# Two weight half chunks kept for a layer's second tile, and a v ring of four rows

## What was changed

The halves of column chunk 3 of `peer_w_q` (`KEPT`) are loaded once a layer, into places of their own, with semaphores of their own; the second tile of the layer reads them again. The four-place ring carries the other 26 half chunks of a stage. For the places: the v ring goes from six rows to four (its waits go by `RING_V`, and the gather of v row n waits for row n - 4 in place of n - 6), which gives one; and the mixer's scratch `sS, stu, oda, og` goes from its own 2048 words into the first half of the decay tensor `M` (for stage 0 into the first two rows of the u ring), which gives the other. `buckets` and the rotary scratch `rt` go elsewhere too. The second block's plan is the same. Hunks that only hand the new argument on, or replace `RING` by `RING_V`, are left out.

```diff
@@ -48,6 +48,7 @@
 NKEY = 128
 TOPK = 16
 RING = 6
+RING_V = 4
 EARLY = 4
 DIAGS = 8

...
@@ -177,6 +178,7 @@
 HALF = KD // 2 * CH
 NHALF = 4
 IN_ORDER = (4, 0, 1, 5, 2, 3)
+KEPT = (("q", 3, 1), ("q", 3, 0),)
 SUB_BLOCKS = CHUNK * NT // SUB

 DVE_AT = {
...
@@ -279,9 +281,17 @@

         w = part(2, SLOT, at=0)
         wh = part(NHALF, HALF, at=0)
-        wd = part(3, 2, D)
+        wd = part(3, 2, D, at=2 * SLOT)
         M = part(SUB_BLOCKS, SUB, SUB, at=2 * SLOT)
         assert pos[0] == 2 * SLOT + 4 * D
+
+        def mixer_parts(flat):
+
+            maps = flat[:, 0:4 * SEQ].rearrange("p (a m s) -> p a m s", a=2, m=2)
+            heads = flat[:, 5 * SEQ:7 * SEQ].rearrange("p (h n) -> p h n", h=QH)
+            return maps, flat[:, 4 * SEQ:5 * SEQ], heads, flat[:, 7 * SEQ:8 * SEQ].rearrange("p (h e) -> p h e", h=GH)
+
+        later_parts = mixer_parts(arena[:, 2 * SLOT:2 * SLOT + 8 * SEQ])
         common = pos[0]
         lamrow = part(DEPTH, 4, QK)
         gainrow = part(DEPTH, P)
...
@@ -299,10 +309,12 @@
         lrT = part(P)

         urow = part(RING, D)
-        vrow = part(RING, D)
+        vrow = part(RING_V, D)
         bias_rows = vrow[:, 0:2, :].rearrange("p a n -> p (a n)")
         onehot = vrow[:, 2:4, :].rearrange("p a n -> p (a n)")
-        buckets = vrow[:, 4, 0:NG * AH]
+        buckets = urow[:, 2, 0:NG * AH]
+        opening_parts = mixer_parts(urow[:, 0:2, :].rearrange("p a n -> p (a n)"))
+        kept_place = [part(HALF)]
         score = part(PH, 2, NKEY)
         rs2 = part(2, NKEY)
         rv = part(2, TOPK)
...
@@ -333,16 +345,13 @@
         bT = part(2, P)
         zc = part(2, P + 2)
         stt = part(NCH, SEQ)
-        sS = part(2, 2, SEQ)
-        stu = part(SEQ)
-        oda = part(QH, P)
-        og = part(GH, GDV)
+        kept_place.append(part(HALF))
         sgr = part(GH, GDV)
         zg, lg, cb, eb, qb, kd = (part(P) for _ in range(6))
         qsel = part(P, GH)
         atT = part(GH, CHUNK)
         kdn = part(P)
-        rt = sS.rearrange("p a m s -> p (a m s)")[:, 0:4 * 16 * ROT].rearrange("p (a b e) -> p a b e", a=4, b=16)
+        rt = proj[:, 2 * CH:2 * CH + 4 * 16 * ROT].rearrange("p (a b e) -> p a b e", a=4, b=16)
         extra = part(EARLY - 2, SLOT, at=natural)
         hiddenT = part(EARLY, 2, SEQ)
         gated = part(2, FP)
...
@@ -770,13 +781,20 @@
                 pe.wait_ge(took[0], n + 1)
                 return pb[:, 4 + 2 * (n % 2), :]

-            def half_chunk(o, part, first=0, between=None):
-
-                n = halves.n
-                halves.add(1)
-                s = n % NHALF
-                pe.wait_ge(h_ready[s], 16 * (n // NHALF + 1))
-                wk = wh[:, s, :].rearrange("p (k n) -> p k n", n=CH)
+            def half_chunk(o, part, first=0, between=None, kept=None):
+
+                if kept is None:
+                    n = halves.n
+                    halves.add(1)
+                    s = n % NHALF
+                    pe.wait_ge(h_ready[s], 16 * (n // NHALF + 1))
+                    wk = wh[:, s, :].rearrange("p (k n) -> p k n", n=CH)
+                    after = h_free[s]
+                else:
+                    n, L, last = kept
+                    pe.wait_ge(kept_ready_w[n], 16 * (L + 1))
+                    wk = kept_place[n].rearrange("p (k n) -> p k n", n=CH)
+                    after = kept_free[n] if last else None
                 for k in range(KD // 2):
                     ins = nc.tensor.matmul(o, h1[:, part * (KD // 2) + k, :], wk[:, k, :],
                                            start=part == first and k == 0, stop=part != first and k == KD // 2 - 1)
...
@@ -821,6 +839,12 @@
             def stage(i):
                 L, t = divmod(i, NT)
                 keys = (t + 1) * P
+                sS, stu, oda, og = later_parts if i else opening_parts
+
+                def kept_half(matrix, c, part):
+
+                    piece = (matrix, c, part)
+                    return (KEPT.index(piece), L, t == NT - 1) if piece in KEPT else None

                 def scores(h):

...
@@ -1098,11 +1122,11 @@
                     for c in (2, 3):
                         yield f"q{c}a"
                         o = place(f"q{c}")
-                        half_chunk(o, 0)
+                        half_chunk(o, 0, kept=kept_half("q", c, 0))
                         yield f"qt{c - 1}"
                         query_columns(c - 1)
                         yield f"q{c}b"
-                        fills(half_chunk(o, 1), f"q{c}")
+                        fills(half_chunk(o, 1, kept=kept_half("q", c, 1)), f"q{c}")
                         yield f"qs{c - 1}"
                         query_scores(c - 1)
                     yield "qt3"
...
@@ -3933,14 +3959,14 @@
                 u, k = divmod(n, TOPK)
                 if n == 0:
                     pool.wait_ge(toep_stored, 16)
-                if n >= RING:
-                    pool.wait_ge(v_used, n - RING + 1)
-                if n - RING >= SHARED:
-                    pool.wait_ge(v_added, n - RING - SHARED + 1)
+                if n >= RING_V:
+                    pool.wait_ge(v_used, n - RING_V + 1)
+                if n - RING_V >= SHARED:
+                    pool.wait_ge(v_added, n - RING_V - SHARED + 1)
                 G.indirect_dma_start(
-                    out=vrow[:, n % RING, :], out_offset=None, in_=table_v,
+                    out=vrow[:, n % RING_V, :], out_offset=None, in_=table_v,
                     in_offset=bass.IndirectOffsetOnAxis(ap=eid[:, u % 4, k:k + 1], axis=0)
-                ).then_inc(v_ready[n % RING], 16)
+                ).then_inc(v_ready[n % RING_V], 16)

             def first_block():
                 mixers = Strewn(stage, early, POOL_AT)
...
@@ -4034,13 +4060,21 @@

             halves = [0]

-            def half(mat, c, part):
-
+            def half(mat, c, part, piece, i):
+
+                src = mat[part * (D // 2):(part + 1) * (D // 2), c * CH:(c + 1) * CH].rearrange("(k p) n -> p k n", p=P)
+                if piece in KEPT:
+                    k = KEPT.index(piece)
+                    if i % NT:
+                        return
+                    if i:
+                        sp.wait_ge(kept_free[k], i // NT)
+                    sp.dma_start(kept_place[k].rearrange("p (k n) -> p k n", n=CH), src).then_inc(kept_ready_w[k], 16)
+                    return
                 n, s = halves[0], halves[0] % NHALF
                 halves[0] += 1
                 if n >= NHALF:
                     sp.wait_ge(h_free[s], n // NHALF)
-                src = mat[part * (D // 2):(part + 1) * (D // 2), c * CH:(c + 1) * CH].rearrange("(k p) n -> p k n", p=P)
                 sp.dma_start(wh[:, s, :].rearrange("p (k n) -> p k n", n=CH), src).then_inc(h_ready[s], 16)

             def small(moves, ready):
...
@@ -4052,18 +4086,21 @@
             def first_block():
                 for i in range(STAGES):
                     L = i // NT
-                    pieces = [(a["w_in"][L], c, part) for c in (IN_ORDER if i else OPENING_ORDER) for part in range(2)]
-                    pieces += [(a["w_out"][L], c, part) for part in ((1, 0) if i else (0, 1)) for c in range(2)]
-                    pieces += [(a["peer_w_q"][L], c, part) for c in range(4) for part in range(2)]
+                    mats = {"p": a["w_in"][L], "o": a["w_out"][L], "q": a["peer_w_q"][L]}
+                    pieces = [("p", c, part) for c in (IN_ORDER if i else OPENING_ORDER) for part in range(2)]
+                    pieces += [("o", c, part) for part in ((1, 0) if i else (0, 1)) for c in range(2)]
+                    pieces += [("q", c, part) for c in range(4) for part in range(2)]
                     for n, piece in enumerate(pieces):
-                        half(*piece)
+                        half(mats[piece[0]], piece[1], piece[2], piece, i)
                         if i == 0 and n == NHALF - 1:
                             small(params[0], par2_ready)
                             sp.dma_start(x[:, 1, :], a["x"][0, P:2 * P, :]).then_inc(x_ready[1], 16)
                         if i == 0 and 2 * NHALF < n <= 2 * NHALF + len(params[1]):
                             small(params[1][n - 2 * NHALF - 1:n - 2 * NHALF], par3_ready)
                 for s in range(NHALF):
-                    sp.wait_ge(h_free[s], halves[0] // NHALF)
+                    sp.wait_ge(h_free[s], (halves[0] - s + NHALF - 1) // NHALF)
+                for k in range(len(KEPT)):
+                    sp.wait_ge(kept_free[k], DEPTH)

             def swiglu(l, s):
                 wg, wu = (a[n][l, s].rearrange("(k p) n -> p k n", p=P) for n in ("ffn_w_gate_2", "ffn_w_up_2"))
```

More of the change, by code:

```diff
@@ L444, in program @@
         h_free = [sem(f"weight_half_free_{s}") for s in range(NHALF)]
+        kept_ready_w = [sem(f"kept_weights_ready_{n}") for n in range(len(KEPT))]
+        kept_free = [sem(f"kept_weights_free_{n}") for n in range(len(KEPT))]
```

(20 more changed lines are left out.)

## The program it belongs to

```python
def first_block(x, ...):
    for i in range(DEPTH):                       # 2 layers
        h = rmsnorm(x, norm_mix[i])
        proj = h @ w_in[i]                       # 1024 x 3088
        ...
        x = x + mixed @ w_out[i]                 # 1024 x 1024
        x = x + peer(rmsnorm(x, norm_ffn[i]), peer_w_q[i], ...)

def peer(xn, w_q, keys1, keys2, u, v):
    q = (xt @ w_q).reshape(T, PEER_HEADS, 2, PEER_HALF)      # 1024 x 2048
    ...                                          # top 16 of 256 candidates, for each of 8 heads
    def block(args):                             # 128 tokens
        xb, eb, gb = args
        ub = jnp.take(u, eb, axis=0)             # 128 picks a token, rows of 1024
        hb = jax.nn.gelu(jnp.einsum('tkd,td->tk', ub, xb), approximate=False)
        vb = jnp.take(v, eb, axis=0)
        return jnp.einsum('tk,tkd->td', gb * hb, vb)
```

## Where the time went without the edit

| | before |
|---|---|
| median of 3 runs | 3126.93 us (3125.62 to 3131.68) |
| span of the profiled execution | 3127.7 us |
| TensorE matmul busy | 2851.3 us, 91% |
| VectorE busy | 1901.0 us, 61% |
| GpSimd busy | 1269.3 us, 41% |
| HBM read | 878.85 MB |
| gathers (software queue) | 547.27 MB |

### Profiler output for the unedited kernel

How to read it: one execution, slowest core, us unless ns; L and a number is a source line. 1 busy time by engine, 2 the same in 40 slices (tenths; PEclk the granted TensorE clock), 3 DMA queues, 4 the chain that set the end, 5 groups by cost and what they waited for, 6 DMA issues and landing times.

```text
span 3127.7 us, 32797 instructions
## 1 busy us (share of the span) xinstructions
PE 2851.3 (91%) x11360; PEld 1708.5 (55%) x11360; DVE 1901.0 (61%) x4102; ACT 860.4 (28%) x2130; POOL 1269.3 (41%) x1159
## 2 busy tenths in 40 slices
PE   8789888898888998968878998999999999999998
PEld 4334333343333443423323677998676775986675
DVE  4576755767656776656663335565675774763674
ACT  3232222222122222212211232222342442221342
POOL 1487766777767777666773001432000000000000
PEclk9898999989999999999999999999999999999999
DMA  7899999999999999999997546665553662445551
GB/s 231 311 380 397 405 405 405 407 395 404 404 403 385 404 406 394 404 390 409 409 409 259 175 131 154 154 162 151 190 202 108 222 209 96 152 143 174 172 202 68
DMA packets 436224, 882.20 MB, mean 282 GB/s; under 512 B 54411, under 2 KB 219051, under 8 KB 435932
## 3 DMA queue, kind: packets, MB, share of 16 engines
q0 software_dynamic: 150112, 547.27, 44.5%
q1 hardware_dynamic: 282864, 332.52, 32.4%
q10 hardware_dynamic: 3084, 0.31, 0.1%
HBM read 878.85 MB, written 1.16 MB: 281 GB/s over the span
## 4 chain that ended last, share of the span: by engine, by line
PE 57%; DMA 15%; POOL 11%; DVE 9%; issue 5%; ACT 2%; SPq 1%; POOLq 0%; DVEq 0%; ACTq 0%
PE pb L1381 13%; DMA arena<-in_peer_v,arena 9%; PE pb L1283 9%; PE pb L1744 6%; DMA arena<-in_peer_u,arena 5%; POOL arena L3927 5%; POOL arena L3940 5%; PE pb L1463 5%; PE pb L781 5%; PE pb L1617 5%; PE pb L1433 2%; DVE arena L2447 2%; PE pb L1614 2%; PE pb L697 2%; ACT arena L3605 1%
## 5 line engine op out<-in xcount | busy, mean ns | idle before, releaser
L1283 PE MATMUL pb<-arena,hT 128*128 128x512 f32 x2016 | 979.4, 621 | 182.1 <-DMA arena<-in_peer_v,arena 158.8
L1283 PEld LDWEIGHTS pb<-arena,hT 128*128 128x128 f32 x2016 | 372.2, 195 | 712.8 <-issue 629.0
L2447 DVE CUSTOM_DVE_ANT_0 arena<-arena,xn 128x1024 f32<-128x1024 f32 x410 | 502.9, 1234 | 337.1 <-DMA arena<-in_peer_u,arena 336.5
L3940 POOL DMA_INDIRECT arena<-in_peer_v,arena x512 | 559.0, 1092 | 223.9 <-issue 125.7
L3927 POOL DMA_INDIRECT arena<-in_peer_u,arena x512 | 556.2, 1086 | 201.7 <-issue 143.4
L3850 POOL TENSOR_TENSOR st<-st,mhalf 128x1 f32<-128x1 f32 (+1 forms) x46 | 34.8, 757 | 1205.8 <-DVE st L1954 899.1
L781 PE MATMUL pb<-arena,hT 128*128 128x512 f32 x752 | 344.6, 600 | 16.4 <-DVE cells L1874 7.4
L1381 PE MATMUL pb<-arena 128*128 128x256 f32 x1280 | 286.7, 381 | 4.5 <-ACT arena L3571 3.3
L1381 PEld LDWEIGHTS pb<-arena 128*128 128x128 f32 x1280 | 243.7, 191 | 42.6 <-issue 9.3
L781 PEld LDWEIGHTS pb<-arena,hT 128*128 128x128 f32 x752 | 140.7, 192 | 186.9 <-issue 166.5
L1381 PE MATMUL pb<-arena,hT 128*128 128x256 f32 x960 | 221.3, 381 | 2.1 <-ACT hT L3167 2.1
(11 more groups left out here) (420 smaller groups left out, 3603.3 us busy)
## 6 DMA issues: line engine op xcount, KB each, us to landing
arena<-in_w_in SPq DMA_DIRECT2D x48, 1024.0 KB, 11.7
arena<-in_ffn_w_gate SPq DMA_DIRECT2D x44, 1024.0 KB, 5.4
arena<-in_ffn_w_up SPq DMA_DIRECT2D x44, 1024.0 KB, 8.0
arena<-in_ffn_w_down SPq DMA_DIRECT2D x44, 1024.0 KB, 10.1
arena<-in_attn_w_in SPq DMA_DIRECT2D x72, 512.0 KB, 6.8
arena<-in_peer_w_q SPq DMA_DIRECT2D x32, 1024.0 KB, 11.6
arena<-in_ret_w_in SPq DMA_DIRECT2D x16, 2048.0 KB, 8.1
arena<-in_w_out SPq DMA_DIRECT2D x16, 1024.0 KB, 11.6
```

What stands on the lines that cost most here:

```text
L1283: ins = nc.tensor.matmul(pb[:, 2 * t + half, :], diag[:, n % DIAGS, :], vrow[:, n % RING, half * CH:(half + 1) * CH], start=n % PICKS == 0 ...
L2447: V.tensor_tensor_reduce(out=row, in0=row, in1=xn[:, n // PICKS % NT, :] if n < first else pflat[:, 0:D], scale=1.0, scalar=0.0, op0=ALU.m ...
L3940: G.indirect_dma_start(out=vrow[:, n % RING, :], out_offset=None, in_=table_v, in_offset=bass.IndirectOffsetOnAxis(ap=eid[:, u % 4, k:k + ...
```

## Expected

The prediction took HBM traffic to bound the first block: 3126.9 us, less 10.5 for four omitted loads, plus 5 for deeper DMA dips from the shorter v ring, gave about 3121 us, range 3108 to 3142.

## Measured

The edit cost 2.5% of the run time.

| | before | after |
|---|---|---|
| median | 3126.93 us (3125.62 to 3131.68, 5 runs) | 3208.23 us (3194.34 to 3211.17, 5 runs) |
| ratio to before, 95% interval | | 1.0251 (1.0238 to 1.0263) |
| span of the profiled execution | 3127.7 us | 3204.8 us |
| HBM read | 878.85 MB | 874.66 MB |

The account below looks back on a forecast made before the run.

Parts of the forecast that it names:

- What comes from HBM bounds the first block: First block, about 160 to 1640 us: DMA engines move 380 to 409 GB/s, so HBM traffic sets the time.
- The moved buffers cost nothing: Buffers given new places: they add no instruction and no new wait was seen from them.
- The ring will bind often: First block, v ring: a v gather takes 14.2 us in all, where four rows last 12.5 us.
- The sum: Time of a v gather: landing 11.2 us, issue 1.1 us, row on TensorE 1.9 us, together 14.2 us.
- Most of the landing is queueing ... two rows fewer leave about 9 us of queue ... DMA seldom runs dry: First block: 4.5 MB outstanding; about 9 us of queue left, twice the longest wait of 4.1 us; loss 5 us.
- the dips of before (a quarter more): First block: slices under 400 GB/s cost some 20 us; a quarter of that, 5 us, was added.
- The four loads are worth 10.5 us: Last query chunk's two halves, once in each of two layers: 4.2 MB less at about 400 GB/s saves 10.5 us.
- The way to the other side: First block: shorter ring doubles dips, lengthens TensorE's v-row waits; 25 us instead of 5, about 3142 us; slower, chance 0.32.
- The lower end of the range, 3108 us: Whole kernel: the fastest time in the predicted range of 3108 to 3142 us.

## Afterwards

### Why the prediction was wrong

The prediction was 3121 us (3108 to 3142), a small gain; the change made the kernel slower by 81 us, 2.5%. For each of 512 picks GpSimd gathers 128 rows of u and 128 rows of v, and the v rows wait in a ring of places until TensorE has read them. The main cause is this v ring: with it cut from six rows to four, and all weights loaded as before, the kernel took 3204.7 us, 76.7 us more than before, the same ratio as the whole change (1.0247 against 1.0251).

- **What comes from HBM bounds the first block.** Right for six rows, as far as the runs go: the DMA rate was 402 GB/s from 200 to 1600 us, a seventh v or u row brought nothing that can be seen, and with TensorE busy for 121 us less in that stretch the kernel was only 13 us faster. With four rows it no longer holds: the rate was 379 GB/s.
- **The moved buffers cost nothing.** Right within the noise. With all of them moved, one half kept and six v rows the kernel took 3123.5 us, 4.4 us less than before.
- **The ring will bind often.** Right: landing, issue and the row on TensorE (14.2 us) were seen to be longer than four picks last (12.5 us), and GpSimd's wait on TensorE went from 98 to 221 us over the span. The sum left out that a free place waits 1.5 us for its next gather and a landed row 1.3 us for TensorE (means with four rows).
- **"Most of the landing is queueing ... two rows fewer leave about 9 us of queue ... DMA seldom runs dry", so a loss of 5 us.** This is the step that failed; the loss measured 77 us. The landing itself was judged well (7.9 us in the mean with four rows). The error is to take it for a reserve, and it has three parts. First, none of it was put down as what a gather needs in any case. No v gather landed in under 4.1 us in any of these traces, and with three rows, where the time of a pick goes with the ring, the mean was 6.5 us with 3.2 other gathers still under way. (The Trainium skill, "DMA: Bandwidth & Descriptors", section "Bandwidth", gives 6.15 us for a 1 MB transfer issued from GpSimd, the busy time of the DMA engines, for twice the bytes of a gather here. The three-row trace agrees only in that a transfer has a time of its own; no run here shows a gather with nothing beside it.) So what could still be given away with four rows was 1.5 us by the landing with three, or some 3 to 4 us by the least ones, an estimate, and not 9. Second, it compared the reserve with the longest of GpSimd's waits on TensorE as they were with six rows, 4.1 us. Such a wait is what is left of a disturbance after the ring has taken up its part; in the changed kernel the longest was 8.5 us, and the rate fell to 6 GB/s in a slice of 5 us. Third, it took the loss in proportion to the dips of before (a quarter more), where each row taken away cost about three times the one before it: in all 20, 77 and 265 us with five, four and three rows.
- **The four loads are worth 10.5 us.** Too large. With six rows, leaving out the same four loads took 4.3 us off (ratio 0.9983, 0.9972 to 0.9994). With four rows no gain from them was seen, though one of 4 us would be within the noise.
- **The way to the other side** was named rightly (deeper dips, longer waits on the shorter ring), but with 25 us for it instead of 77. The lower end of the range, 3108 us, had no working behind it.

How the 77 us come about: a v place goes round from freed to issued, landed, read and freed. With four rows this took 12.7 us, which is 3.184 us a pick, against 18.3 us and 3.047 us with six; 0.137 us times 512 picks is 70 us. To keep the old pace four rows would have had 12.2 us, of which 4.8 went to the two short waits and the row on TensorE (1.5, 1.3 and 2.0 us); the landing would have had to be 7.4 us, and it was 7.9. Part of it is TensorE's other work between rows (the mixer's matmuls with 1 MB half chunks of weights, and its contractions of many small matmuls), during which no place comes free: with half of each half chunk's matmuls and four fifths of the contractions' small matmuls left out, four rows cost 46.7 us more than six instead of 76.7, so about 30 us (give or take 8). It isn't the sum of rows: five and five took 3141.4, four u and six v rows 3180.9 us. Nor is it the lower clock: TensorE was granted half its clock for 92 us of the 1400 with six rows and for 102 with four and nothing else changed. In the changed kernel it was 119 us; with its v gathers issued two picks later only 72 us, and that still took 3200.9 us. Whether the order of issue has a share is open: the later order brought the changed kernel no gain that counts (3200.9 us), but with six rows it cost 32 us by itself, so a gain may hide behind that cost.

How the other 47 us are shared isn't settled. One thing argues from the traces: GpSimd, which issues both kinds of gather in one fixed order, has little time to spare. With six rows its gathers, its other work and the gaps between them fill 2.72 us of the 3.05 us of a pick. What it loses on a taken place it gets back at 0.33 us a pick at best; a wait of 8.5 us takes 26 picks by this estimate. With four rows it waited 98 us more on TensorE between gathers 64 and 480 and 34 us less on VectorE, and the stretch grew by 57 us.

### What to carry to other kernels

Cost a ring that feeds a saturated transfer queue by its round, not by its mean queue. A round is the time from freed to issued, the landing, the wait to be read and the use; rows times the time of a step must exceed it. The landing can shrink only to what it takes with little ahead of it; one run with the ring made much too short gives an upper bound for that. Near that point the loss grows with every row (here 0, 20, 77 and 265 us for six, five, four and three rows), so a row that was cheap to take says nothing of the next one. Where one engine issues for two rings in a fixed order, look at both rings and at the time that this engine has to spare (here 0.33 us of 3.05): the times went with the shorter ring. Bytes saved in a stretch at full rate brought less than their share here (4.3 us of 10.5, interval 2 to 9), and nothing that could be seen once a ring was the bound.

### What the runs showed of the hardware

- A 0.52 MB gather of 128 rows landed in 11.9, 9.9, 7.9 and 6.5 us in the mean with six, five, four and three places for it (7.4, 6.0, 4.5 and 3.2 other gathers under way at its issue), and never under 4.1 us.
- GpSimd issued such gathers every 1.25 us at best (0.94 us and 0.30 us between them); in the mean the gather instruction took 1.09 us.
- The DMA engines of one core moved 402 GB/s over 1400 us with two rings of six; no gain from a seventh row on either side was seen.
- In the kernel after, TensorE was busy for 1.27 of the 5 us up to 669 us; its granted clock was 0.50 from 667.6 to 684.7 us, though it was busy nearly all of the time from 669 us on.
- The times at half clock don't order the runs: 92 us of 1400 in the kernel before, 65 with five v rows (+20 us), 102 with four (+77 us), 119 in the changed kernel (+81 us), 72 in the changed kernel with its v gathers two picks later (3200.9 us).
